# Layer norms token tile by token tile, with the feed-forward's first products by tile and its down products two blocks late

## What was changed

The last two units of the mix, and the last two of the down products, are summed together, one bank after another (`accumulate_last`), so that tile 0's sums end before tile 1's begin. Each token tile is normed, turned and split by itself, in chunks of four features. The first two gate blocks are computed token tile by token tile (`gate_tile`, 128 token columns instead of 256): both blocks for tile 0, then the transposes of tile 1, then both blocks for tile 1. For that the second gate unit has high and low buffers of its own. The down product of block b-2 follows the gate product of block b, with the hidden values in `mh` and `ml`, which hold four blocks.

```diff
+        ahead_hi = sb("ahead_hi", [P, UNIT], F32R, ph)
+        ahead_lo = sb("ahead_lo", [P, UNIT], F32R, ph)
...
-        ffn_units(2, a["w_ff1_2"][0], a["w_ff2_2"][0], FF2, False)
+        for b in range(FF2 // FB + 2):
+            if b < FF2 // FB:
+                add_w(("gate", 2, b), rows(a["w_ff1_2"][0], 0, KD, FB * b, FB))
+            if b >= 2:
+                add_w(("down", 2, b - 2), rows(a["w_ff2_2"][0], 2 * (b - 2), 2, 0, D))
         NU = len(units)
+        AHEAD = U[("gate", 2, 1)]
...
+            def accumulate_last(halves):
+                for t in range(NT):
+                    for n in range(2):
+                        for x_, (hi, lo, lh, ll, c0) in enumerate(halves):
+                            wh, wl = (x[:, :].rearrange("p (k n) -> p k n", n=D) for x in (hi, lo))
+                            for j in range(2):
+                                xh, xl = (x[:, c0 + j, P * t:P * (t + 1)] for x in (lh, ll))
+                                o, ws = banks[2 * t + n][:, :], slice(512 * n, 512 * n + 512)
+                                mm(o, xh, wh[:, j, ws], False, False)
+                                mm(o, xh, wl[:, j, ws], False, False)
+                                m = mm(o, xl, wh[:, j, ws], False, x_ == 1 and j == 1)
...
+            def turn_tile(t):
+                for c in range(2):
+                    pe.wait_ge(sig["x3_done"], 2 * t + c + 1)
+                    for k in range(4):
+                        m = tr(banks[X3_BANK[t][c]][:, P * k:P * (k + 1)],
+                               xres[:, t, P * (4 * c + k):P * (4 * c + k + 1)])
+                    m.then_inc(sig["turned"], 1)
...
+            def ffn_relu(n):
...
+                def gate_tile(b, t):
+                    wv = [x[:, :].rearrange("p (k n) -> p k n", n=FB) for x in take(("gate", 2, b))]
+                    for j in range(2):
+                        for k in range(KD):
+                            if j == 0 and k % 4 == 0:
+                                pe.wait_ge(sig["xt_lo"], 3 * KD + 2 * t + k // 4 + 1)
+                            c0 = S * j + P * t
+                            m = three(banks[4 + 2 * (b % 2)][:, c0:c0 + P], wv, (xth, xtl),
+                                      lambda w: w[:, k, P * j:P * (j + 1)], lambda x: x[:, k, P * t:P * (t + 1)],
+                                      k == 0, k == KD - 1)
+                    return m
+
+                gate_tile(0, 0)
+                gate_tile(1, 0)
+                turn_tile(1)
+                for b in range(2):
+                    gate_tile(b, 1).then_inc(sig["unit_used"], 1)
+                for b in range(2, nb):
+                    hi, lo = take(("gate", 2, b))
+                    pe.wait_ge(sig["act_gate"], 2 * g0 + b - 1)
+                    project_T(hi, lo, 4 + 2 * (b % 2), xth, xtl).then_inc(sig["unit_used"], 1)
+                    hi, lo = take(("down", 2, b - 2))
+                    pe.wait_ge(sig["h_split"], g0 + b - 1)
+                    accumulate(5, hi, lo, mh, ml, 2 * ((b - 2) % 4), b == 2, False)
+                last = [(*take(("down", 2, b)), mh, ml, 2 * (b % 4)) for b in (nb - 2, nb - 1)]
+                pe.wait_ge(sig["h_split"], g0 + nb)
+                accumulate_last(last)
...
-                accumulate(4, hi, lo, mh, ml, 2 * u4, u4 == 0, u4 == 3)
-            to_T(3, xres, 4)
-            ffn_relu(FF2, 3 * KD)
+                accumulate(4, hi, lo, mh, ml, 2 * u4, u4 == 0, False)
+            last = [(*take(("mix", u4)), mh, ml, 2 * u4) for u4 in (2, 3)]
+            pe.wait_ge(sig["mg_ready"], 8)
+            accumulate_last(last)
+            turn_tile(0)
+            ffn_relu(FF2)
...
             for u4 in range(4):
-                split_ahead(("mix", u4), 1 if u4 == 3 else 2)
-            evac_T(3, xth, None)
+                split_ahead(("mix", u4))
+            for t in range(NT):
+                for c in range(2):
+                    act.wait_ge(sig["turned"], 3 * KD + 2 * t + c + 1)
+                    act.copy(x3_chunks(xth, t, c), x3_turned(t, c)).then_inc(sig["xt_hi"], 1)
             ffn_relu(FF2)
...
-            layer_norm(0, 4, s_ln1)
-            evac_T(3, xth, xtl, None)
+            def x3_low(t):
+                for c in range(2):
+                    dve.wait_ge(sig["xt_hi"], 3 * KD + 2 * t + c + 1)
+                    tt(x3_chunks(xtl, t, c), x3_turned(t, c), x3_chunks(xth, t, c).bitcast(F32),
+                       ALU.subtract).then_inc(sig["xt_lo"], 1)
+
+            tile_norm(0, 0, 4, s_ln1)
+            tile_norm(1, 0, 4, s_ln1, lambda: x3_low(0))
+            x3_low(1)
             ffn_relu(FF2)
-            layer_norm(1, 5, s_ln2)
+            for t in range(NT):
+                tile_norm(t, 1, 5, s_ln2)
```

More of the change, by code:

```diff
@@ L271, in build, with ffn_units @@
             add_w(("rnn_out", u), rows(a["a_w_out"][0], 2 * u, 2, 0, D))
-        def ffn_units(f, up, down, n, gated):
+        def ffn_units(f, up, down, n):
             nb = n // FB
             for b in range(nb + 1):
-                if b < nb and gated:
+                if b < nb:
                     for hf in range(2):
@@ L279, in ffn_units @@
                         units.append(("pair", (up, 4 * hf, FB * b, n)))
-                elif b < nb:
-                    add_w(("gate", f, b), rows(up, 0, KD, FB * b, FB))
                 if b:
                     add_w(("down", f, b - 1), rows(down, 2 * (b - 1), 2, 0, D))
-        ffn_units(0, a["ffn_w_gu"][0], a["ffn_w_down"][0], FF1, True)
+        ffn_units(0, a["ffn_w_gu"][0], a["ffn_w_down"][0], FF1)
         for s_ in range(4):
@@ L297, in build @@
             add_w(("w_o", u), rows(a["b_w_o"][0], 2 * u, 2, 0, D))
-        ffn_units(1, a["ffn_w_gu"][1], a["ffn_w_down"][1], FF1, True)
+        ffn_units(1, a["ffn_w_gu"][1], a["ffn_w_down"][1], FF1)
         w_in2 = a["w_in_2"][0]
@@ L312, in build, with hi_of, lo_of @@
             add_w(("mix", u), rows(a["w_out_2"][0], 2 * u, 2, 0, D))
-        ffn_units(2, a["w_ff1_2"][0], a["w_ff2_2"][0], FF2, False)
-        NU = len(units)
+        for b in range(FF2 // FB + 2):
[3 more added lines that the diff above has]
+                add_w(("down", 2, b - 2), rows(a["w_ff2_2"][0], 2 * (b - 2), 2, 0, D))
+        NU = len(units)
+        AHEAD = U[("gate", 2, 1)]
+        def hi_of(u):
+            return ahead_hi if u == AHEAD else whi[u % N_SPLIT]
+        def lo_of(u):
+            return ahead_lo if u == AHEAD else wlo[u % N_SPLIT]
         def gate_pieces(g, slot):
@@ L357, in build @@
         QK_BANK = (2, 3, 6, 7)
+        X3_BANK = ((5, 7), (0, 1))
         SLAB2_BANKS = {7: (4, 5), 8: (2, 3), 9: (2, 3), 10: (2, 3)}
@@ L528, in gpsimd_program @@
             root_ln(0)
-            pool.wait_ge(sig["x3_done"], 2)
+            pool.wait_ge(sig["x3_done"], 4)
             for i, nm in enumerate(("ln2_g_2", "ln2_b_2")):
@@ L545, in take @@
                 pe.wait_ge(sig["low_done"], u + 1)
-                return whi[u % N_SPLIT], wlo[u % N_SPLIT]
+                return hi_of(u), lo_of(u)
             def three(out_, stat_, mov, cols_s, cols_m, start, stop):
@@ L586, in accumulate @@
                 m.then_inc(sig["unit_used"], 1)
+            def accumulate_last(halves):
[9 more added lines that the diff above has]
+                                m = mm(o, xl, wh[:, j, ws], False, x_ == 1 and j == 1)
+                            if (t, n) == (1, 1):
+                                m.then_inc(sig["unit_used"], 1)
+                        if (t, n) != (1, 1):
+                            m.then_inc(sig["acc_done"], 1)
             def turn_quarter(j, acc, g):
@@ L623, in opening, with to_T @@
                 return aside
-            def to_T(i, src, acc=None):
+            def to_T(src):
                 for t in range(NT):
[L628 to L631, removed]
+                    pe.wait_ge(sig["zn_dve"], t + 1)
+                    pe.wait_ge(sig["zn_act"], t + 1)
+                    if t == 0:
                         pe.wait_ge(s_cst, 16)
-                    if i == 3:
-                        pe.wait_ge(sig["x3_done"], t + 1)
                     for k in range(KD):
-                        if acc is not None and t == 0 and k >= 6:
-                            pe.wait_ge(sig["added"], 4 * acc + 2 + k - 6 + 1)
                         m = tr(banks[BANK_ORDER[k]][:, P * t:P * (t + 1)], src[:, t, P * k:P * (k + 1)])
@@ L679, in ffn @@
                         accumulate((1, 3)[f], hi, lo, hth[(b - 1) % 2], htl[(b - 1) % 2], 0, b == 1, b == nb, aside)
-            def ffn_relu(n, xt):
+            def ffn_relu(n):
                 nb = n // FB
                 g0 = 22
[L684 to L694, removed]
@@ L697, in tensor_program @@
-            to_T(0, zn)
+                def gate_tile(b, t):
[9 more added lines that the diff above has]
+                    return m
@@ L698, in tensor_program @@
+                last = [(*take(("down", 2, b)), mh, ml, 2 * (b % 4)) for b in (nb - 2, nb - 1)]
```

(81 more changed lines are left out.)

## The computation

```python
def layer_norm(x, g, b):
    mu = jnp.mean(xf, axis=-1, keepdims=True)
    var = jnp.mean(jnp.square(xf - mu), axis=-1, keepdims=True)
    return (xf - mu) * lax.rsqrt(var + LN_EPS) * g + b

mix = jnp.einsum("bsd,de->bse", merged, w_out[l])
x = layer_norm(DEEPNORM_ALPHA * x + mix, ln1_g[l], ln1_b[l])
h = jnp.square(jax.nn.relu(jnp.einsum("bsd,df->bsf", x, w_ff1[l])))
ff = jnp.einsum("bsf,fd->bsd", h, w_ff2[l])
x = layer_norm(DEEPNORM_ALPHA * x + ff, ln2_g[l], ln2_b[l])
```

## Where the time went without the edit

| what | value |
|---|---|
| time, median of 3 runs | 1165.23 us (1165.17 to 1166.42) |
| the profiled execution, its own time | 1165.14 us |
| its span | 1163.3 us |
| TensorE busy (PE) | 1105.2 us, 95% of the span |
| VectorE busy (DVE) | 710.7 us, 61% |
| ScalarE busy (ACT) | 571.6 us, 49% |
| chain that ended last, TensorE's share | 87% |
| the same, VectorE's share | 7% |

### Its profile

The page is one execution under the profiler, slowest core; times in us unless marked ns, Lnnn a source line. Parts: engine busy times, 40 slices in busy tenths (PEclk is TensorE's granted clock), DMA queues, the critical chain, the costliest instruction groups (busy, mean ns, idle before and its releaser), DMA issues.

```text
span 1163.3 us, 15706 instructions
## 1 busy us (share of the span) xinstructions
PE 1105.2 (95%) x6382; PEld 959.2 (82%) x6382; DVE 710.7 (61%) x939; ACT 571.6 (49%) x819; POOL 29.2 (3%) x42
## 2 busy tenths in 40 slices
PE   5998799999999999998999999999999897999996
PEld 5997588888888789777888888897899786999995
DVE  5768765544558764765565564575566677555555
ACT  6687664443447452554554354454455334444441
POOL 0110010000000000000100000000000000000000
PEclk9999899999999998998999999999999898999998
DMA  9444446556545665000485655554434454556530
GB/s 296 135 126 149 144 152 221 186 174 217 181 145 154 182 199 179 1 1 21 145 263 176 217 181 174 189 182 151 138 115 140 145 182 143 186 177 207 168 132 37
DMA packets 128487, 183.52 MB, mean 158 GB/s; under 512 B 8688, under 2 KB 101040, under 8 KB 128288
## 3 DMA queue, kind: packets, MB, share of 16 engines
q1 hardware_dynamic: 126896, 178.08, 47.0%
q0 software_dynamic: 1232, 4.08, 1.1%
q10 hardware_dynamic: 288, 0.36, 0.1%
HBM read 181.45 MB, written 1.05 MB: 157 GB/s over the span
## 4 chain that ended last, share of the span: by engine, by line
PE 87%; DVE 7%; ACT 3%; issue 2%; DMA 1%; POOL 0%; POOLq 0%; SPq 0%; DVEq 0%; ACTq 0%
PE bank L537 82%; PE bank L540 5%; DVE wlo L1693 1%; ACT whi L1200 1%; DVE xres L1699 1%; DMA raw<-in_a_w_in 1%; ACT L1189 1%; DVE rr L1874 1%; DVE ii L1693 0%; ACT work L1189 0%; DVE bn L2470 0%; ACT xc L1189 0%; DVE work L1693 0%; POOL rstd L485 0%; DVE o L1693 0%
## 5 line engine op out<-in xcount | busy, mean ns | idle before, releaser
L1693 DVE TENSOR_TENSOR wlo<-raw,whi 128x2048 fp32r<-128x2048 f32 (+2 forms) x173 | 391.7, 2269 | 166.3 <-ACT whi L1200 165.2
L1200 ACT CAST whi<-raw 128x2048 fp32r<-128x2048 f32 (+2 forms) x173 | 326.3, 1892 | 88.1 <-PE bank L537 87.6
L537 PE MATMUL bank<-xth,whi 128*128 128x256 f32 x704 | 203.4, 289 | 1.2 <-issue 0.8
L537 PE MATMUL bank<-whi,xth 128*128 128x512 f32 (+1 forms) x512 | 201.3, 397 | 1.8 <-DVE xtl L1693 1.8
L537 PE MATMUL bank<-xtl,whi 128*128 128x256 f32 x704 | 201.4, 286 | 0.0
L537 PE MATMUL bank<-xth,wlo 128*128 128x256 f32 x704 | 201.3, 286 | 0.0
L537 PE MATMUL bank<-wlo,xth 128*128 128x512 f32 (+1 forms) x512 | 197.0, 389 | 0.0
L537 PEld LDWEIGHTS bank<-xth,whi 128*128 128x128 f32 x704 | 137.3, 195 | 3.5 <-issue 2.8
L537 PE MATMUL bank<-whi,xtl 128*128 128x512 f32 (+1 forms) x512 | 138.6, 389 | 0.0
L537 PEld LDWEIGHTS bank<-xtl,whi 128*128 128x128 f32 x704 | 137.3, 195 | 0.6
L537 PEld LDWEIGHTS bank<-xth,wlo 128*128 128x128 f32 x704 | 137.0, 195 | 0.0
(11 more groups left out here) (250 smaller groups left out, 1284.7 us busy)
## 6 DMA issues: line engine op xcount, KB each, us to landing
raw<-in_ffn_w_gu SPq DMA_DIRECT2D x88, 512.0 KB, 5.1
raw<-in_w_ff SPq DMA_DIRECT2D x32, 1024.0 KB, 5.2
raw<-in_ffn_w_down SPq DMA_DIRECT2D x22, 1024.0 KB, 5.0
raw<-in_w_in SPq DMA_DIRECT2D x20, 1024.0 KB, 5.1
raw<-in_a_w_in SPq DMA_DIRECT2D x12, 1024.0 KB, 7.8
raw<-in_a_w_out SPq DMA_DIRECT2D x6, 1024.0 KB, 5.0
raw<-in_kv_w SPq DMA_DIRECT2D x6, 1024.0 KB, 5.3
raw<-in_b_w_q SPq DMA_DIRECT2D x6, 1024.0 KB, 6.3
```

Source lines behind the costliest of these rows:

```text
L537: return pe.matmul(out_, lhs, rhs, start=start, stop=stop, skip_group_check=True)
L1200: act.copy(whi[u % N_SPLIT][0:np_, 0:n], raw[u % N_RAW][0:np_, 0:n]).then_inc(sig["rounded"], 1)
L1693: return dve.tensor_tensor(out_, x, y, op)
```

## Timing with the edit

The kernel now needs 2.3% more time.

The changed kernel takes 1191.41 us (median of 4 runs), the kernel before 1165.2 us: ratio 1.0232, 95% interval 1.0199 to 1.0266. It is slower by 26 us. One of the four runs took 1200.47 us, and the kernel before too took 1174.5 us in some of its other executions and about 1165 in most, so a time from a single run can be some 9 us off.

A forecast was written before the change was run, and what follows sets the result against it. The prediction took TensorE to bound the kernel, with real gaps near the change only at the two layer norms. Terms -5.2 - 3.3 + 9.8 + 2.0 + 0.6 + 0.4 gave +4.3 us: 1169.5 us, within 1164 to 1176.

The forecast's parts named there:

- the mechanism that was named: First two gate blocks: 192 products of 128 columns replace 96 of 256, each hardly shorter; 9.8 us more.
- TensorE resumes earlier: At the first norm: tile 0's gate products no longer wait for tile 1, so TensorE resumes some 5.2 us earlier.
- two gate blocks, products alone: First two gate blocks: 21.3 us against 11.5, 9.8 us more, plus 0.6 for products at the low clock.
- turning tile 1 between: Between the two tiles' gate products: transposes, rounding and subtraction take TensorE about 2 us.
- the other gate and down blocks: At the last two down units: a wait of about 0.4 us for the last block's low half.
- from the last product's start to the end: At the end: tile 0's norm of 6.6 us is hidden but for the wait for its second half; 3.3 us saved.
- 192 x 0.11 = 21.3 us: First two gate blocks: 128-column products priced at 0.11 us each, from 48-column rows; 9.8 us above the 11.5 before.
- the low clock after the gap covers some more products (0.6): After the gap at the first norm: some more products run at the low clock, 0.6 us added.
- a cost above 0.12 us: First two gate blocks: if a 128-column product costs above 0.12 us, the kernel is slower still; no total given.
- The rival that was named: Gate products of 128 columns take 0.06 us, the 9.8 us vanish, about 1160 us; faster by over 0.2% got 0.14.
- The two gains: Early start at the first norm, 5.2 us, and tile 0's norm hidden at the end, 3.3 us.
- the 10.4 in the sum: First two gate blocks by tile: the added 9.8 us for products and 0.6 for the low clock.

## Afterwards

### Why the prediction was wrong

Forecast were 1169.5 us, 4.3 us more than before; measured were 1191.41 us, 26 us more. The direction was right, and so was the mechanism that was named, more products that hardly get shorter with fewer columns. But that mechanism is the smaller part of the loss; the larger part, the clock, was put at 0.6 us.

The main cause: the 192 products of 128 columns are entered at TensorE's low clock, after it had waited 3.1 us for tile 0's low parts, and they never bring the clock back. From 965 to 1012 us the granted clock is 0.50 (1.2 of 2.4 GHz), and each product takes 0.21 us. With nothing altered but the gap, filled by 14 products whose result is overwritten, the same kernel took 1169.9 us, its short products at clock 1.00. With the first two gate blocks put back to 256 columns behind the turn of both tiles, and the rest of the change kept, it took 1164.46 us. Why products of 128 columns do not raise the clock is not shown.

The spans differ by 26.0 us (1189.3 and 1163.3), and the starts on TensorE's timelines divide them:

| term | forecast, us | measured, us | from |
|---|---|---|---|
| TensorE resumes earlier | -5.2 | -5.1 | 965.14 against 970.26 |
| two gate blocks, products alone | +9.8 and +0.6 for the low clock | +27.5 | 192 in 41.0 (985.65 - 965.14, 1008.74 - 988.22) against 96 in 13.5 (970.26 to 983.74) |
| turning tile 1 between | +2.0 | +2.6 | 985.65 to 988.22 |
| third gate block, first half at the low clock | none | +1.8 | 7.55 against 5.76 |
| the other gate and down blocks | +0.4, a wait | +2.4 | from the first two blocks' end to the last product's start: 172.0 against 167.8, less 1.8 |
| from the last product's start to the end | -3.3 | -3.2 | 8.6 against 11.8 |

- The step that failed is the price "192 x 0.11 = 21.3 us", with "the low clock after the gap covers some more products (0.6)". The 0.11 us came from products of 48 columns at full clock, and it holds for 128 columns at full clock: when one later gate block was computed so, with no wait before it, its 96 products took 10.7 us. The 0.6 us leave room for only six products more at 0.21 us than before the change, so the forecast took for granted that the clock would come back soon after the gap, as it does before the change, where it is back by 975 us. Here that return came with 256-column products only. When each of the 192 products streamed all 256 columns, twice the arithmetic, the clock was back after 3.1 us and the kernel took 1171.84 us. Measured, the 192 products took 41.0 us in place of the 21.3 counted. The forecast did say that a cost above 0.12 us would make the kernel slower still, but gave that no price.
- The hint stood in the rows the price was read from. In the kernel before, the 48-column products follow each other after 0.11 us for some 4.3 us, and then after 0.21. The windows of that kernel, either side of this point (the granted clock is the third number from the end):

```profile
451.30:455.60 4.30, 4.30 (x40) 4.30 (x39) 3.06 (x3) 3.07 (x2) 0.00 (x0) 1.00 0.84 246
455.60:457.50 1.90, 1.90 (x11) 1.90 (x10) 0.00 (x0) 0.00 (x0) 0.00 (x0) 0.53 0.42 113
```

  Reading on for 2 us would have shown that a run of short products and full clock do not go together of themselves. That would have raised the right doubt, though not given the rule: products of 128 columns that are entered at full clock kept it.
- The Trainium skill (TensorE: Matmul & The Clock Gate, Part 1: The HAM clock gate) says that the array's default is 1.2 GHz and that "activity releases the throttle". The trace agrees for 256-column products; for 43 us of 128-column products, with TensorE shown busy, it does not.
- The rival that was named, 128-column products at 0.06 us and 1160 us in all, fell: at full clock they take 0.11. The Trainium skill (TensorE: Matmul & The Clock Gate, Back-to-back issue gap) says that in a stream of weight loads and products both set the spacing. This case agrees in kind: 0.11 us for 48 and for 128 columns.
- The two gains were sized well: the early start and the early norm of tile 0 are worth 8.3 us together. Even at full clock the costs are above that. With the gap filled, the 192 products took 21.5 us against 13.5 (8.0 more), turning tile 1 took 2.1, and the down products lost their 2.4; the kernel is still slower than before (ratio 1.0031, 1.0012 to 1.005).
- That this kernel with the gap filled comes out at 1169.9 us, so near the 1169.5 forecast, is in part luck: the products by tile cost 8.0 us there in place of the 10.4 in the sum (it set 21.3 us against 11.5 at full clock, but before the change the two blocks take 13.5, the first 4 us at the low clock), and the down products made up for it.
- A term that was missed: the down products. Their stationary side is read from `mh` and `ml` now, and they follow each other after 0.234 us in place of 0.227; a down block takes 5.62 us (1016.29 to 1021.91) against 5.46. Sixteen of them make 2.6 us, about the 2.4 of the table. The wait of 0.4 us that the forecast had there, for the last block's low half, does not show: the last two units start 0.52 us after the pair of products before them (1169.12 and 1169.64), where pairs elsewhere follow each other after 0.47.

### What to carry to other kernels

Before a product is cut into smaller ones, look at the clock at which the pieces will start: here a price read at full clock held only where the stretch was entered at full clock, and a wait of 3 us in front of it was enough to double it. Read the row that a price is taken from a few microseconds further, with the granted clock beside it. Where small products must follow a gap, work in the gap can be worth more than the early start: here 3.3 us of useless products gave back 21.5 us. But leaving the products whole was better still: 1164.46 us against 1169.9.

### What the runs showed of the hardware that was not expected

- TensorE's clock has a memory under 128-column products: entered at 0.50 they stay there for 43 us (40.6 us without a break in the kernel before with its first two gate blocks cut), entered at 1.00 they stay there for 43 us (384 products, 0.11 us each). Products of 48 columns did lose the full clock, after 4.3 us. Few columns alone do not decide it: right behind those, from 457.6 us, the kernel before has 64 products of 64 columns with weights 15 wide, not in fp32r, 0.083 us apart, and during these the clock came back (0.50 from 460.6 to 462.0 us, 1.00 from 462.6). What decides was not tried.
- A wait shorter than 3.1 us can come before the low clock. In the kernel before TensorE waited 1.9 us until 393.76 us, and the clock fell 0.5 us after it had resumed; in the change with the gap filled a wait of 1.05 us left it at 1.00.
- Twice the arithmetic was faster: 192 products of 256 columns made the kernel 19.6 us shorter than 192 of 128.
- The same 128x512 products follow each other 3% more slowly with their stationary side in `mh` (0.234 us) than in `hth` (0.227). The record of a single one, which overlaps that of the next, is 1.5% longer (397 against 391 ns). These are groups of the two kernels over 1016 to 1150 us, before and after (count, then busy us and mean ns of one):

```profile
L537 PE MATMUL bank<-whi,hth 128*128 128x512 f32 x102 | 32.1, 391 | 0.0
```

```profile
L551 PE MATMUL bank<-whi,mh 128*128 128x512 f32 x96 | 30.3, 397 | 0.0
```

  The mix, which reads `mh` in the kernel before, has the slower spacing there too. Whether the place or the shape of the buffer makes it, or something else, was not tried.
